# Mixer heads of a DeltaNet layer: who makes the decayed keys and the output norm, and where two loads stand

## The edit

The decayed keys of a head are no longer made by DVE at the start of its step, but by ACT, four tiles each, at the end of the step before, right behind the squares of the same keys. The scalar part of the output norm moves from DVE to POOL (four dependent column operations instead of one), two more column operations are computed on POOL ahead, and the scaling of the output tokens goes to ACT, in the next step. In step 0 the lower part of the next head's value weights is made before the last block level on DVE, not after it. The loads of `h` and `pT` are issued in step 1 ahead of the block exchange, not behind it.

```diff
@@ dn_sp
                 for n in range(*STEP_LOADS[a:a + 2]):
                     load_piece(sp, n)
-                blocks_sp(sp, a)
                 if a == 1:
                     sp.dma_start(h[:], x_own).then_inc(h_in, 16)
                     sp.dma_start(pT[:], p_own).then_inc(pT_in, 16)
+                blocks_sp(sp, a)
@@ squares_k_act
+            per_tile(lambda t: nc.scalar.activation(kDec[h % 3][:, t, :], bank[BW][:, rng(t)], ACT.Copy,
+                                                    scale=gate[:, h, ED_, t:t + 1])).then_inc(kd_ok, 1)
@@ dn_step_act
                 tanh_v_act(act, c)
+                if b:
+                    normed_out_act(act, b - 1)
                 tanh_q_act(act, c)
                 tanh_z_act(act, c)
+            elif b:
+                normed_out_act(act, b - 1)
@@ dn_step_dve
-            def tail(part):
-                ...
-                if part == 0:
-                    dve.wait_ge(rq_ok, b + 1)
-                    tt(os4[:, 1:2], rq, rq, ALU.mult)
-                    dve.wait_ge(osq_ok, b + 1)
-                    dve.drain()
-                    tt(os4[:, 0:1], os4[:, 0:1], os4[:, 1:2], ALU.mult)
-                    dve.drain()
-                    v.tensor_scalar(os4[:, 0:1], os4[:, 0:1], 1.0 / (P * P), EPS, ALU.mult, ALU.add).then_inc(os_ok, 1)
-                elif part == 1:
-                    dve.wait_ge(or_ok, b + 1)
-                    stt(out=os4[:, 3:4], in0=os4[:, 2:3], scalar=0.5 * P ** -0.5, in1=rq, op0=ALU.mult, op1=ALU.mult)
-                    dve.drain()
-                    v.tensor_scalar(oTok[:], oTok[:], os4[:, 3:4], None, ALU.mult).then_inc(on_ok, 1)
@@
             solved(0)
-            if a is not None:
-                tt(kDec[a % 3], t4(bank[BW]), bc(gate[:, a, ED_, :]), ALU.mult).then_inc(kd_ok, 1)
@@
+                if a == 0:
+                    split_lo_dve(dve, a + 1, V_)
                 blocks_inverse(8, sides=(0,))
                 grown(2)
                 advance(3)
                 blocks_inverse(8, sides=(1,))
                 blocks_out()
                 scaled_values()
-                if p is not None:
+                if a and p is not None:
                     split_lo_dve(dve, a + 1, V_)
-            tail(0)
             if a == HEADS_A - 1:
                 scaled_values()
-            tail(1)
@@ dn_step_pool
                 pool.wait_ge(qn_ok, b + 1)
-                if b:
-                    pool.wait_ge(on_ok, b)
-                g.tensor_tensor(rq, nrmQ[:, 1:2], minusHalf[:, 0:1], ALU.pow).then_inc(rq_ok, 1)
+                g.tensor_tensor(rq, nrmQ[:, 1:2], minusHalf[:, 0:1], ALU.pow)
+                pool.drain()
+                g.tensor_tensor(os4[:, 1:2], rq, rq, ALU.mult)
+                g.tensor_scalar(os4[:, 4:5], rq, 0.5 * P ** -0.5, None, ALU.mult)
@@
         def os_pool(pool, b):
-            pool.wait_ge(os_ok, b + 1)
-            nc.gpsimd.tensor_tensor(os4[:, 2:3], os4[:, 0:1], minusHalf[:, 0:1], ALU.pow).then_inc(or_ok, 1)
+            g = nc.gpsimd
+            pool.wait_ge(osq_ok, b + 1)
+            pool.drain()
+            g.tensor_tensor(os4[:, 2:3], os4[:, 0:1], os4[:, 1:2], ALU.mult)
+            pool.drain()
+            g.tensor_scalar(os4[:, 2:3], os4[:, 2:3], 1.0 / (P * P), EPS, ALU.mult, ALU.add)
+            pool.drain()
+            g.tensor_tensor(os4[:, 2:3], os4[:, 2:3], minusHalf[:, 0:1], ALU.pow)
+            pool.drain()
+            g.tensor_tensor(os4[:, 3:4], os4[:, 2:3], os4[:, 4:5], ALU.mult).then_inc(or_ok, 1)
+
+        def normed_out_act(act, h):
+            act.wait_ge(or_ok, h + 1)
+            nc.scalar.activation(oTok[:], oTok[:], ACT.Copy, scale=os4[:, 3:4]).then_inc(on_ok, 1)
@@ dn_act
                 dn_step_act(act, b, c, a, p)
+            normed_out_act(act, HEADS_A - 1)
```

More of the change, by code:

```diff
@@ L621, in hybrid_trunk @@
         rq = nrmQ[:, 2:3]
-        os4 = sbd("os4", [P, 4])
+        os4 = sbd("os4", [P, 5])
         zBuf = sbd("zF", [P, 3, P])
@@ L652, in hybrid_trunk @@
         qn_ok = sem("qn_ok")
-        rq_ok = sem("rq_ok")
         dec_done = sem("dec_done")
@@ L678, in hybrid_trunk @@
         osq_ok = sem("osq_ok")
-        os_ok = sem("os_ok")
         or_ok = sem("or_ok")
@@ L1277, in advance @@
                     tt(oTok[:], oTok[:], bank[BO][:, P:2 * P], ALU.add).then_inc(o_ok, 1)
-            def tail(part):
-                if b is None:
-                    return
-                if part == 0:
-                    dve.wait_ge(rq_ok, b + 1)
-                    tt(os4[:, 1:2], rq, rq, ALU.mult)
-                    dve.wait_ge(osq_ok, b + 1)
-                    dve.drain()
-                    tt(os4[:, 0:1], os4[:, 0:1], os4[:, 1:2], ALU.mult)
-                    dve.drain()
-                    v.tensor_scalar(os4[:, 0:1], os4[:, 0:1], 1.0 / (P * P), EPS, ALU.mult, ALU.add).then_inc(os_ok, 1)
-                elif part == 1:
-                    dve.wait_ge(or_ok, b + 1)
-                    stt(out=os4[:, 3:4], in0=os4[:, 2:3], scalar=0.5 * P ** -0.5, in1=rq, op0=ALU.mult, op1=ALU.mult)
-                    dve.drain()
-                    v.tensor_scalar(oTok[:], oTok[:], os4[:, 3:4], None, ALU.mult).then_inc(on_ok, 1)
             def masked(l):
```

## The computation

```python
qkv = silu(causal_depthwise_conv(h @ w_in[qkv columns], conv_w))   # 4 taps
q = l2norm(q) * DK ** -0.5;  k = l2norm(k)
g = cumsum(-exp(a_log) * softplus(a_logit + dt_bias))              # within chunks
lower = where(strict, (k * beta) @ k.T * decay, 0)
u, w = triangular_solve(lower + I, [v * beta, k * beta * exp(g)])
k_dec = k * exp(g_last - g)
for n in chunks:                                                   # the state walks
    v_new = u[n] - w[n] @ state
    o = q_dec[n] @ state + attn[n] @ v_new
    state = state * exp(g_last[n]) + k_dec[n].T @ v_new
o = rmsnorm(o, norm_w) * silu(z)
mix = o @ w_out
```

## The kernel as it stood

| | us |
|---|---|
| median of 3 runs | 566.58 (565.68 to 609.12) |
| the profiled execution | 566.71, span 564.7 on its slowest core |
| PE / DVE / ACT / POOL busy in the span | 497.3 / 271.8 / 185.9 / 188.0 |
| stretch 91 to 124 (step 2) | PE busy 28.55 of 33, DVE 24.04 |
| stretch 124 to 153 (step 3) | PE busy 27.44 of 29, DVE 22.16 |
| stretch 182 to 211 (step 5) | PE busy 27.36 of 29, DVE 23.45 |
| stretch 282 to 310 (steps 9 and the way out) | PE busy 25.43 of 28, DMA share 0.99 |
| stretch 340 to 400 (first MLP) | PE busy 60.00 of 60, DMA share 1.00 |
| stretch 460 to 520 | PE busy 55.49 of 60, DMA share 1.00 |
| kDec on DVE (L1387) | 8 times, median 0.681 |

### Its profile

The page is one execution under the profiler, slowest core; times in us unless marked ns, Lnnn a source line. Parts: engine busy times, 40 slices in busy tenths (PEclk is TensorE's granted clock), DMA queues, the critical chain, the costliest instruction groups (busy, mean ns, idle before and its releaser), DMA issues.

```text
span 564.7 us, 8240 instructions; the slowest of 8 cores (553.0 to 564.7 us)
## 1 busy us (share of the span) xinstructions
PE 497.3 (88%) x2952; PEld 317.5 (56%) x2952; DVE 271.8 (48%) x638; ACT 185.9 (33%) x437; POOL 188.0 (33%) x228
## 2 busy tenths in 40 slices
PE   0899698789899999988889999999998968999982
PEld 0647576577777787756565566666543323444430
DVE  0645848586868786867244643333022352101134
ACT  4647324262626262604012633333012042000022
POOL 3436647364646463724000744333002000000000
PEclk9999799999999999989789999999999988999998
DMA  7930055615141414255999999999999999999950
GB/s 172 276 107 23 12 114 118 201 24 169 27 143 49 146 46 128 63 173 168 262 327 323 301 336 327 320 332 334 326 299 296 324 329 321 320 333 335 326 199 19
DMA packets 58455, 119.25 MB, mean 211 GB/s; under 512 B 26096, under 2 KB 30576, under 8 KB 58416
## 3 DMA queue, kind: packets, MB, share of 16 engines
q1 hardware_dynamic: 58416, 118.73, 68.3%
HBM read 115.57 MB, written 3.15 MB: 210 GB/s over the span
## 4 chain that ended last, share of the span: by engine, by line
issue 39%; PE 31%; POOL 7%; DVE 7%; DMA 6%; POOLq 4%; DVEq 2%; ACT 2%; SPq 0%; ACTq 0%
PE psum L195 11%; PE psum L233 4%; PE psum L231 4%; PE psum L232 4%; POOL tapsV L865 3%; POOLq L868 2%; DMA low_blocks<-work 2%; DMA inv_blocks<-blk 2%; PE psum L1003 2%; DMA lowBlk<-low_blocks 2%; PE psum L1109 2%; PE psum L979 1%; PE psum L994 1%; DVEq L1364 1%; PE psum L1091 1%
## 5 line engine op out<-in xcount | busy, mean ns | idle before, releaser
L195 PE MATMUL psum<-wRawMore,X 128*64 128x512 f32 (+1 forms) x184 | 63.5, 596 | 0.0
L195 PE MATMUL psum<-wRawMore,Y 128*64 128x512 f32 (+1 forms) x200 | 63.0, 595 | 0.0
L1737 POOL TENSOR_TENSOR rs<-ms,small 128x1 f32<-128x1 f32 (+1 forms) x6 | 3.3, 547 | 164.9 <-DVE ms L1730 164.9
L231 PE MATMUL psum<-aH,wHL 128*128 128x512 f32 x104 | 47.4, 456 | 4.8 <-DVE wHL L221 4.8
L865 POOL TENSOR_TENSOR tapsK<-tapsK 128x511 f32<-128x511 f32 (+2 forms) x24 | 30.8, 1298 | 47.5 <-ACT tapsK L838 46.3
L195 PEld LDWEIGHTS psum<-wRawMore,Y 128*64 128x64 f32 (+1 forms) x200 | 25.8, 158 | 32.5 <-issue 29.8
L865 POOL TENSOR_TENSOR tapsV<-tapsV 128x511 f32<-128x511 f32 (+2 forms) x24 | 34.3, 1444 | 24.6 <-ACT tapsV L838 23.5
L233 PE MATMUL psum<-aL,wHL 128*128 128x512 f32 x104 | 42.3, 407 | 0.0
L232 PE MATMUL psum<-aH,wHL 128*128 128x512 f32 x104 | 41.9, 402 | 0.0
L195 PEld LDWEIGHTS psum<-wRawMore,X 128*64 128x64 f32 (+1 forms) x184 | 22.9, 155 | 31.6 <-issue 30.7
L1668 POOL TENSOR_TENSOR lowRawMore<-wRawMore,wHi 128x512 fp32r<-128x512 f32 x10 | 28.0, 2818 | 24.6 <-ACT wHi L1657 24.6
(11 more groups left out here) (300 smaller groups left out, 1020.2 us busy)
## 6 DMA issues: line engine op xcount, KB each, us to landing
wRawMore<-in_panels SPq DMA_DIRECT2D x122, 512.0 KB, 17.3
wRaw<-in_panels SPq DMA_DIRECT2D x86, 512.0 KB, 12.6
work<-in_x SPq DMA_DIRECT2D x4, 512.0 KB, 7.3
low_blocks<-work SPq DMA_DIRECT2D x8, 256.0 KB, 2.6
xScaled<-inv_blocks SPq DMA_DIRECT2D x16, 64.0 KB, 2.6
inv<-inv_blocks SPq DMA_DIRECT2D x16, 64.0 KB, 2.8
inv_blocks<-blk SPq DMA_DIRECT2D x16, 32.0 KB, 1.9
h<-in_x_own SPq DMA_DIRECT2D x1, 512.0 KB, 5.4
```

Source lines behind the costliest of these rows:

```text
L195: return nc.tensor.matmul(o, x, w, start=first, stop=last)
L231: nc.tensor.matmul(o, wh, xh, start=first, stop=False)
```

## Measured

The kernel now needs 1.5% less time.

The changed kernel takes 557.16 us (median of 4 runs, 556.99 to 557.82); the kernel before took 566.58 us in its first three runs and 567.99 us (565.68 to 609.12) with one more beside the changed one. The ratio is 0.985, 95% interval 0.9814 to 0.9886: 1.5% faster, 8.5 us.

A forecast was written before the change was run, and what follows sets the result against it. The prediction took TensorE to pace the mixer's steady steps, busy 27.4 of 29 us, with its waits mostly at the step boundary. Terms of 5 + 0.7 + 0.5 + 3 - 1 = 8.2 us gave 558.5 us, range 553 to 565.

The forecast's parts named there:

- The main cause: Step boundary: without the norm's tail DVE opens the step some 2 us sooner, and TensorE's 0.79 us wait goes.
- 1.0 us for each of the steady steps: Mixer steps 3 to 7: shorter waits of TensorE at the step boundary give 1.0 us each, 5 us in all.
- The output transpose was to start 0.3 us earlier: Step boundary: POOL's four operations, at most 0.55 us each, let the transpose start near 182.3 instead of 182.61.
- 0.68 us for the decayed keys in step 7: Step 7, led by DVE up to its block exchange: the 0.68 us of the decayed keys counts there too.
- 3 us for moving the loads forward: Step 2: the load of h stands ahead of its first block transfer; moved forward, it gives back 3 us.
- The 33 us: Step 2's length as the prediction took it, against 29 us for other steps.
- 1 us lost at the start: Step 0: TensorE's 4.85 us wait goes, but it runs into the block exchange; with a slower clock, 1 us lost.
- 0.5 us for the last steps: End of the mixer: the last two steps give 0.5 us.
- The sum of 8.2 us: Whole kernel: predicted gain, 5 + 0.7 + 0.5 + 3 - 1 = 8.2 us.
- The strongest way to no gain: POOL's and ACT's chains delay convolution and transpose 0.5 us a step, h load hits head 1's exchange: 569 us.

## Afterwards

### Why the prediction was right, and where its terms were off

**The main cause, as forecast.** The kernel became faster because the output norm, a serial chain of small operations, no longer stands between DVE's last work of one step and its first of the next. Before, it held DVE for 2.0 us there, 0.66 us of that waiting for POOL. With the norm's part alone put back, the kernel took 564.86 us, a ratio of 0.9984 to the kernel before with an interval that holds 1, and the four steady steps of the mixer went from 27.7 back to 28.9 us on all cores. With the norm's part as the only change to the kernel before, those steps took 27.4 to 27.9 us, and the stretch from the start of step 3 to step 7's block store 133.7 us on cores at full clock, the same as with the whole change, against 139.6 before. It isn't the work taken off DVE that paid: with nothing but the scaling of the output tokens returned to DVE, a 0.46 us operation behind a wait of 1.48 us for POOL, the ratio was 1.0012 and the steps 28.9 to 29.1 us, though the keys and the norm's scalar part were still off it. The Trainium skill, "Perfetto Trace Analysis", section "Tensor Engine Instruction", says that ACT, DVE and GpSimd execute in strict order of issue; the trace agrees, since nothing that stood behind the waiting operation ran before it. The prediction named this path, gave 558.5 us with 553 to 565, and 557.16 us was measured.

**1.0 us for each of the steady steps.** Measured: 1.2 us in steps 3 to 6, and 1.1 us in step 7 at a granted clock of 1.00 (24.0 us, on one core, to 22.9), where 1.0 + 0.68 had been counted: 5.9 us in all, on cores at that clock, against 5.7. Inside the 1.2 us two terms were off. The output transpose was to start 0.3 us earlier, which would have left about half of the 0.66 us wait before it; the wait went altogether. With the norm's part alone 0.18 us of it were left: POOL's four operations took 1.85 us where 2.2 had been allowed. The rest went because TensorE itself came later, for which the prediction had no term: 1.2 us of decayed keys stand ahead of ACT's squares of the queries, and the decay matmuls then wait 0.65 us for these. With ACT's order turned round that wait went, and 0.18 us stood before the transpose again. Start to start, the stretch from the decay matmuls to the first state update shrank by 1.96 us, from 5.54 to 3.58, while the two waits that the trace shows in it add up to only 1.45. The same section of the Trainium skill says that TensorE's end times are computed from an instruction's size and not observed; the trace agrees in so far as idle time understated here what spacing of starts showed.

**0.68 us for the decayed keys in step 7.** Read at equal clock, about as forecast: 0.5 us. With the keys on DVE and the new norm, step 7 up to its blocks' store took 23.4 us at a clock of 1.00 and 24.9 at 0.93, against 22.9 and 24.4 with the whole change. But what the keys gave there they had cost before. With only the keys put back on DVE, steps 3 to 6 were 27.73, 27.87, 27.39 and 27.40 us, in sum 0.4 us shorter than with the whole change, and the total of 558.78 us isn't told apart from 557.16. Beside the old norm the keys' part paid more in step 7, 1.0 us (23.0 against 24.0), and nothing in the steps.

**3 us for moving the loads forward.** This was the term most wrongly sized. The 33 us was the length of a window, 91 to 124 us, not of the step: from decay matmuls to decay matmuls that core took 31.7 us, against 29.0 in step 3. And the long step was not every core's: in that execution four cores took 29.2 to 29.9 us and the others 31.2 to 35.5. The undelayed cores gained next to nothing: with the whole change most cores took 29.4 us, and those at a clock of 0.94 30.6. The mean fell by 1.6 us. What the loads do is clear. Issued just ahead of the block store they delay its landing to 3.2 to 5.5 us on the cores of the kernel before; forward, it lands after 2.3 to 2.6 us on all 40 cores of five kernels. Where the blocks then took 8.0 us or more out and back, DVE waited, the state's update behind that came late, and PE idled for 1.49 to 2.87 us: on four cores before, on one with the norm alone changed, on one with only the loads put back. Where they took 7.5 us or less PE waited at most 0.23 us. That is six of 24 cores with the loads behind and none of 40 with them forward. What it is worth in total stays open: with the loads put back, all else changed, the kernel took 559.95 us, a ratio of 0.9903 (0.987 to 0.9936), and that interval overlaps the 0.9814 to 0.9886 of the whole change. The Trainium skill, "DMA: Bandwidth & Descriptors", section "Queues, rings and completion order", says that each DMA engine consumes descriptors of a ring in order; the trace is in line with that, as the store behind the two loads landed late and without them did not.

**1 us lost at the start.** Making the lower part of the next head's value weights earlier, in step 0, was to trade TensorE's 4.85 us wait for one at the block exchange, at a loss of 1 us. The trade came: on seven cores the first wait fell to 0.6 us or nothing, and 4.0 to 4.7 us now stand before the stage behind the exchange; on the slowest core it is 2.02 and 2.45 us. The loss didn't, and no gain either: from the start of step 1 to the start of step 2 it was 32.3 us on average before and 32.2 us after. Step 2 does start at 85.8 us instead of 86.6, but the 0.8 us is there before step 1 begins, and the kernel with the norm alone, which leaves this part out, starts step 2 at 85.2 us.

**The rest.** 0.5 us for the last steps: up to the last output transpose 1.4 us were gained, and behind it 0.9 us lost, 0.6 on balance, all within what the cores of one execution differ by. The sum of 8.2 us came near the measured 8.5 partly by luck: step 2 gained 1.6 us where 3 had been counted, and the start, where 1 was to be lost, shows 0.8 that the change didn't make.

The strongest way to no gain was longer chains on POOL and ACT that delay convolution and transpose, and a load of `h` that hits the block exchange of head 1 instead. ACT's chain did delay TensorE, by 0.65 us at the decay matmuls, but that was less than what the boundary gave. The load didn't hit that exchange: from its first issue to its last landing it took 6.1 to 6.8 us over the cores, against 6.3 to 8.8 before.

### What to carry to other kernels

An engine that opens the next step should not end the last one inside a serial chain of small operations, whether it computes them or waits for them. Move the chain's end too: a single 0.46 us operation left behind kept the whole delay. Work that stands in no such chain may stay where it is. When work moves to a third engine, look at what it now stands ahead of there: 1.2 us of copies on ACT put a 0.65 us wait on TensorE. And price a step from one mark to the same mark of the next step, and on all cores: one core's window of 33 us held a step of 31.7, with a delay that half of the cores didn't have. Compare cores at equal granted clock, too: step 7 differed by 1.5 us between cores at 1.00 and at 0.93, more than the change was worth there.

### What the runs showed of the hardware

- Column operations (128x1) on POOL: 0.19 us for a product or a scaling, 0.55 to 0.58 us for a power, and 0.44 us for a product that came first behind the long convolution. POOL's chain of four took 1.85 us, from 172.96 to 174.81.
- The clock after idle time: on core 1 of the kernel before, TensorE was busy 7.08 of the 10 us up to 110 us, and the granted clock fell from 1.00 to 0.72 in the next 12, between the levels of 1.2 and 2.4 GHz on average. Its step 2 took 35.5 us, although its longest wait in it was 2.85 us. Core 6 had a wait of 2.87 us in the same step and was busy 7.09 of the same 10 us; its clock stayed at 1.00 and its step 2 took 31.7 us. So the wait alone doesn't tell whether the clock falls. These are the windows of core 1 and then of core 6:

```profile
100.00:110.00 10.00, 7.08 (x74) 5.29 (x73) 6.39 (x16) 2.69 (x5) 4.79 (x4) 1.00 0.69 194
110.00:122.00 12.00, 12.00 (x84) 9.86 (x83) 8.49 (x18) 7.34 (x25) 3.67 (x3) 0.72 0.05 18
```

```profile
100.00:110.00 10.00, 7.09 (x73) 5.13 (x72) 5.86 (x15) 2.69 (x5) 4.56 (x4) 1.00 0.64 175
110.00:122.00 12.00, 11.96 (x106) 10.55 (x107) 10.64 (x20) 8.17 (x27) 6.16 (x5) 1.00 0.18 64
```

The columns are the window, its length, the busy time of PE, PEld, DVE, ACT and POOL with their instructions, the granted clock, the DMA share and GB/s.
